# First block of a two-layer kernel: the adaptive layer's weighting on VectorE, projection first, and the second tile's mixing behind the first tile's queries

### What is the reference?

```python
def first_block(...):
    h = rmsnorm(x, g_mix[l])
    z = h @ w_in[l]                                  # 1024 x 4096
    ...
    a = pool_mixer(z_pool, ...) @ w_branch_pool[l]
    b = short_conv_mixer(z_c, z_b, z_v, ...) @ w_branch_conv[l]
    m = jax.nn.sigmoid(gate_a) * a + jax.nn.sigmoid(gate_b) * b
    x = x + m @ w_out[l]
    h2 = rmsnorm(x, g_ffn[l])
    x = x + peer_ffn(h2, w_q[l], sub_keys[l], expert_u[l], expert_v[l])
def peer_ffn(h, w_q, sub_keys, expert_u, expert_v):  # per block of 128 tokens
    q = (hb @ w_q).reshape(128, 8, 2, 128)           # 1024 x 2048
    s = jnp.einsum('thpc,hpkc->thpk', q, sub_keys)
    top_s, top_i = lax.top_k(s, 16)
    ...
    u = expert_u[idx]                                # 8 heads x 16 picks a token
    act = gelu(einsum('thkd,td->thk', u, hb))
    return jnp.einsum('thk,thkd->td', (gates * act), expert_v[idx])
def hybrid_layer(x, c, w_ada, b_ada, ...):           # second block
    mods = jax.nn.silu(c) @ w_ada + b_ada            # 1024 x 6144, one row
    shift1, scale1, gate1, shift2, scale2, gate2 = jnp.split(mods[:, None, :], 6, axis=-1)
    ...                                              # projections, RWKV, attention, output
    return x + gate2 * moe_ffn(...)                  # 32 experts, top 4
```

### What was edited?

The adaptive layer's weights are multiplied by the row on VectorE, eight operations over the four chunks of a part, and summed over the partitions by four matmuls of TensorE against ones, where there were 32. The stream begins with the first projection; the adaptive parts come behind z chunks 3, 6, 9, 12, 14 and 15. The first projection waits for the turned input block by block, and x is loaded in two halves. The branches, the output projection and the first queries are done for the first tile, with half of the second tile's branches between; the rest of its branches and its output projection come behind the first tile's queries. The second tile's norm and first queries come behind pick 1, and the queries of the other three pairs of heads between picks 3 and 13 (before: two pairs ahead of all picks, the last behind pick 6). Queries and keys have ring slots of their own among the five that hold no gathered rows. Selection of the next pair of heads starts at pick 9 (before: pick 2). On VectorE the table of reciprocal counts shrinks from 1024 to 64 columns.

```diff
-ADA_Z = 3
+ADA_AT = {3: 0, 6: 1, 9: 2, 12: 3, 14: 4, 15: 5}
...
-    seq = [("ada", g) for g in range(4)]
+    seq = []
     for n in range(N_Z):
         seq.append(("z", n))
-        if n % ADA_Z == ADA_Z - 1 and n // ADA_Z + 1 < N_PARTS:
-            seq += [("ada", 4 * (n // ADA_Z + 1) + g) for g in range(4)]
+        if n in ADA_AT:
+            seq += [("ada", 4 * ADA_AT[n] + g) for g in range(4)]
...
-G_SLOTS = (9, 10, 11, 0, 1, 2, 3)
-GB = len(G_SLOTS)
+Q_SLOTS = (0, 1, 3, 4, 0, 1, 3, 4)
+FREE = (0, 1, 3, 4, 2)
+G_SLOTS = tuple(sorted(set(range(SLOTS)) - set(FREE)))
+GB, NF = len(G_SLOTS), len(FREE)
...
+LOADS = list(range(C_Q + 2)) + [C_KEYS] + list(range(C_Q + 2, C_KEYS)) + list(range(C_MB, C_MOE))
+SELECT_AT, PIECES, EXP_PIECE = 9, 15, 9
+SECOND_AT = 1
+QUERIES_AT = {3: (1, 0), 5: (1, 1), 7: (2, 0), 9: (2, 1), 11: (3, 0), 13: (3, 1)}
...
-            sp.dma_start(xres[:], xd.rearrange("(a p) d -> p a d", p=P)).then_inc(loaded_x, 16)
-            for n in range(C_MOE):
-                if C_MB <= n < C_MB + N_GATHER:
-                    sp.wait_ge(chunk_done, n - NF + 1)
-                    if n == C_MB + N_FIRST:
-                        sp.wait_ge(v_done, PICKS - LEFT)
-                elif C_MB + N_GATHER <= n < C_MB + N_GATHER + GB:
+            for tt in range(TT):
+                sp.dma_start(xres[:, tt, :], xd[tt * P:(tt + 1) * P, :]).then_inc(loaded_x[tt], 16)
+            held = {}
+            for n in LOADS:
+                if C_MB + N_GATHER <= n < C_MB + N_GATHER + GB:
                     sp.wait_ge(v_done, PICKS - GB + (n - C_MB - N_GATHER) + 1)
-                elif n >= SLOTS:
-                    sp.wait_ge(chunk_done, n - SLOTS + 1)
+                elif slot_of(n) in held:
+                    sp.wait_ge(chunk_done, held[slot_of(n)] + 1)
+                if n == C_MB + N_FIRST:
+                    sp.wait_ge(v_done, PICKS - LEFT)
+                held[slot_of(n)] = n
...
-                dve.tensor_scalar(cb[:, k, :], ones[:, 0:32], stat_c[:, k:k + 1], None, ALU.mult).then_inc(cb_ready, 1)
-            dve.wait_ge(loaded_x, 32)
-            for tt in range(TT):
-                norm(tt, xn[:, tt, :], xres[:, tt, :])
-                scaled(tt, xn[:, tt, :], xres[:, tt, :]).then_inc(xn_ready[0], 1)
...
+            def ada_part(i):
+                first = AT["ada", 4 * i]
+                runs = ada_runs(i)
+                for g in range(4):
+                    dve.wait_ge(landed[slot_of(first + g)], uses(first + g))
+                if i >= 2:
+                    dve.wait_ge(chunk_done, AT["ada", 4 * (i - 2) + 3] + 1)
+                for k in range(KD):
+                    for a, b in runs:
+                        s0 = slot_of(first + a)
+                        src = ring[:, s0:s0 + b - a, k * CW:(k + 1) * CW]
+                        dst = ada_sum[:, i % 2, a:b, :]
+                        if k == 0:
+                            ins = dve.tensor_scalar(dst, src, stat_c[:, 0:1], None, ALU.mult)
+                        else:
+                            ins = dve.scalar_tensor_tensor(dst, src, stat_c[:, k:k + 1], dst, ALU.mult, ALU.add)
+                        if k < KD - 1:
+                            ins.then_inc(vec_step, 1)
+                            steps[0] += 1
+                        else:
+                            ins.then_inc(ada_summed, 1)
+                    if k < KD - 1:
+                        dve.wait_ge(vec_step, steps[0])
...
+            ada_part(1)
+            ada_rows(0)
+            ada_part(2)
             ada_rows(1)
-            ada_rows(2)
...
+            def gated(tt, ks):
+                ts = slice(tt * P, (tt + 1) * P)
+                for k in ks:
+                    dve.wait_ge(br_mm, KD * tt + k + 1)
+                    ab = psum[:, 2 + k % 4, 0:2 * P].rearrange("p (a t) -> p a t", a=2)
+                    ga = zT[:, 12 + k, ts]
+                    gb = zT[:, 20 + k, ts]
+                    dve.tensor_tensor(ga, ab[:, 0, :], ga, ALU.mult).then_inc(vec_step, 1)
+                    steps[0] += 1
+                    ordered(dve.tensor_tensor(gb, ab[:, 1, :], gb, ALU.mult))
+                    dve.tensor_tensor(mT[:, k, ts], ga, gb, ALU.add).then_inc(m_ready, 1)
+            def mixed_in(tt):
                 for m in range(N_O1 // 2):
                     if tt == 0:
                         dve.wait_ge(part_mm, m + 1)
                     else:
                         dve.wait_ge(chunk_done, C_O1 + 2 * m + 2)
                     cs = slice(2 * m * CW, 2 * (m + 1) * CW)
-                    dve.tensor_tensor(xres[:, tt, cs], psum[:, 2 + 2 * tt + m, :], xres[:, tt, cs],
+                    dve.tensor_tensor(xres[:, tt, cs], psum[:, 4 * tt + m, :], xres[:, tt, cs],
                                       ALU.add).then_inc(x_mid, 1)
                 dve.wait_ge(x_mid, (tt + 1) * (N_O1 // 2))
-                norm(tt, xn2[:, tt, :], xres[:, tt, :])
-                dve.wait_ge(loaded_rows, 32)
-                ordered(scaled(tt, xn2[:, tt, :], xres[:, tt, :]))
-                dve.tensor_tensor(h2[tt], xn2[:, tt, :], gffn, ALU.mult).then_inc(xn_ready[1], 1)
+                norm(tt, h2[tt], xres[:, tt, :])
+                dve.wait_ge(loaded_rows, 16)
+                ordered(scaled(tt, h2[tt], xres[:, tt, :]))
+                dve.tensor_tensor(h2[tt], h2[tt], gffn, ALU.mult).then_inc(xn_ready[1], 1)
+            gated(0, range(KD))
+            dve.wait_ge(mod_mm, N_PARTS)
+            mixed_in(0)
+            gated(1, range(4))
...
+            own = selection(0)
+            for _ in range(5):
+                next(own)
+            gated(1, range(4, KD))
+            for _ in own:
                 pass
             others = selections(range(1, TT * NPAIR))
             first = [started(attention(0)), started(mixer(0))]
             for c in range(PICKS):
                 dot(c)
+                if c == SECOND_AT:
+                    mixed_in(1)
                 if c >= SELECT_AT:
...
             def ada(i):
-                first = AT["ada", 4 * i]
-                for g in range(4):
-                    chunk(first + g)
+                pe.wait_ge(ada_summed, sum(len(ada_runs(j)) for j in range(i + 1)))
                 if i >= 2:
                     pe.wait_ge(ada_row, i - 1)
-                for k in range(KD):
-                    for g in range(4):
-                        last = pe.matmul(psum[32 * g:32 * g + 32, 6 + i % 2, 0:CW], cb[:, k, :], wide(first + g)[:, k, :],
-                                         start=(k == 0), stop=(k == KD - 1), skip_group_check=True)
-                        if k == KD - 1:
-                            last.then_inc(chunk_done, 1)
+                for g in range(4):
+                    pe.matmul(psum[32 * g:32 * g + 32, 6 + i % 2, 0:CW], ones[:, 0:32], ada_sum[:, i % 2, g, :],
+                              start=True, stop=True).then_inc(chunk_done, 1)
...
-            pe.wait_ge(cb_ready, KD)
-            ada(0)
             turn(0, xn)
-            pe.wait_ge(hT_ready[0], KD)
             for n in range(N_Z):
                 if n >= 4:
                     pe.wait_ge(z_out, n - 3)
                 channels(AT["z", n], hT, 2 + n % 4).then_inc(chunk_done, 1)
-                if n % ADA_Z == ADA_Z - 1 and n // ADA_Z + 1 < N_PARTS:
-                    ada(n // ADA_Z + 1)
-                    modulation(n // ADA_Z)
-            modulation(N_PARTS - 1)
+                if n in ADA_AT:
+                    ada(ADA_AT[n])
+                    if ADA_AT[n]:
+                        modulation(ADA_AT[n] - 1)
...
+            def branches(tt, ks):
+                ts = slice(tt * P, (tt + 1) * P)
+                for k in ks:
+                    pair = k // 4
+                    if tt == 0 and k % 4 == 0:
+                        chunk(C_BR + 2 * pair)
+                        chunk(C_BR + 2 * pair + 1)
+                    if tt or k >= 4:
+                        pe.wait_ge(m_ready, KD * tt + k - 3)
+                    elif k == 0:
+                        pe.wait_ge(z_out, N_Z)
+                    for b, act_in in ((0, aT), (1, cT)):
+                        w = slot(C_BR + 2 * pair + b).rearrange("p (k c) -> p k c", k=4)
+                        for q in range(4):
+                            last = pe.matmul(psum[:, 2 + k % 4, b * P:(b + 1) * P], w[:, q, (k % 4) * P:(k % 4 + 1) * P],
+                                             act_in[:, q, ts], start=(q == 0), stop=(q == 3))
+                            if tt and k == 4 and b == 0 and q == 0:
+                                last.then_inc(chunk_done, 1)
+                        if tt and k % 4 == 3 and b == 0:
                             last.then_inc(chunk_done, 1)
-                    if k % 4 == 3 and b == 0:
-                        last.then_inc(chunk_done, 1)
-                last.then_inc(br_mm, 1)
-            pe.wait_ge(m_ready, KD)
-            for tt in range(TT):
+                    last.then_inc(br_mm, 1)
...
```

(194 more changed lines are left out.)

66 lines of the change are left out of this document (24 added, 42 removed).

### Where does the old version spend its time?

One profiled execution on the slowest core, in us unless ns is written; L12 is line 12 of the kernel. 1 busy time (PEld: TensorE's weight loads), 2 busy tenths in 40 slices (PEclk: granted clock), 3 DMA queues, 4 the chain that ended last, 5 costly groups with the idle time before them and its releaser, 6 DMA issues.

```text
span 2169.6 us, 27055 instructions
## 1 busy us (share of the span) xinstructions
PE 1842.3 (85%) x10190; PEld 863.3 (40%) x10190; DVE 886.9 (41%) x1911; ACT 496.4 (23%) x1208; POOL 286.4 (13%) x284
## 2 busy tenths in 40 slices
PE   6999976666769988768967999999999999999997
PEld 4888841111116544317853333333333333333332
DVE  3102358888664877644443122212222222222222
ACT  1000133343334543433211111111111111111111
POOL 1000124444432443430000000000000000000000
PEclk9999996666569999878978999999999999999999
DMA  9883379999999999998205999999999999999993
GB/s 391 311 310 144 123 294 421 421 421 420 421 370 420 420 420 421 379 382 354 103 1 230 397 404 407 413 407 406 407 413 410 404 404 414 408 406 408 410 408 142
DMA packets 123381, 772.67 MB, mean 356 GB/s; under 512 B 12132, under 2 KB 12388, under 8 KB 45992
## 3 DMA queue, kind: packets, MB, share of 16 engines
q1 hardware_dynamic: 85776, 500.51, 57.4%
q0 software_dynamic: 36864, 268.45, 30.0%
q10 hardware_dynamic: 664, 2.66, 0.4%
HBM read 770.53 MB, written 1.05 MB: 356 GB/s over the span
## 4 chain that ended last, share of the span: by engine, by line
PE 66%; DMA 16%; DVE 10%; ACT 4%; issue 4%; POOL 0%; SPq 0%; DVEq 0%; ACTq 0%; PEldq 0%; POOLq 0%
PE psum L2091 21%; DMA ring<-in_expert_uv,arena 15%; PE psum L2123 10%; PE psum L1578 5%; PE psum L1706 4%; PE psum L2135 3%; PE psum L2096 3%; PE psum L1681 3%; DVE ring L1154 2%; PE psum L1829 2%; PE psum L2100 1%; PE psum L1663 1%; PE psum L1649 1%; PE psum L1595 1%; DVE arena L1530 1%
## 5 line engine op out<-in xcount | busy, mean ns | idle before, releaser
L1706 PE MATMUL psum<-ring,arena 64*64 64x512 f32 x2048 | 372.2, 816 | 167.3 <-ACT arena L768 166.8
L2091 PE MATMUL psum<-ring,arena 128*64 128x512 f32 x2048 | 448.2, 595 | 1.6 <-DVE arena L1502 1.6
L1154 DVE CUSTOM_DVE_ANT_0 ring<-ring,arena 128x1024 f32<-128x1024 f32 x256 | 311.9, 1225 | 161.6 <-DMA ring<-in_expert_uv,arena 158.6
L642 POOL DMA_INDIRECT ring<-in_expert_uv,arena x256 | 276.3, 1079 | 670.4 <-PE psum L1706 404.1
L2091 PEld LDWEIGHTS psum<-ring,arena 128*64 128x64 f32 x2048 | 144.8, 137 | 300.5 <-issue 300.5
L1706 PEld LDWEIGHTS psum<-ring,arena 64*64 64x64 f32 x2048 | 67.0, 162 | 422.1 <-ACT arena L768 407.0
L2123 PE MATMUL psum<-ring,arena 128*64 128x512 f32 x1024 | 226.8, 595 | 3.1
L1523 DVE TENSOR_SCALAR arena<-psum 128x512 f32<-128x512 f32 x32 | 22.1, 692 | 457.1 <-PE psum L2100 457.1
L1534 DVE TENSOR_TENSOR arena<-arena,psum 128x1024 f32<-128x1024 f32 x64 | 75.3, 1218 | 251.1 <-PE psum L2135 251.1
L928 ACT ACTIVATE arena<-arena 128x512 f32<-128x512 f32 x32 | 20.2, 630 | 584.5 <-DVE arena L1523 584.5
L2123 PEld LDWEIGHTS psum<-ring,arena 128*64 128x64 f32 x1024 | 73.0, 137 | 136.3 <-issue 136.3
(11 more groups left out here) (350 smaller groups left out, 1716.3 us busy)
## 6 DMA issues: line engine op xcount, KB each, us to landing
ring<-in_w_gate_up SPq DMA_DIRECT2D x256, 1024.0 KB, 9.5
ring<-in_w_down SPq DMA_DIRECT2D x128, 1024.0 KB, 7.1
ring<-in_stream SPq DMA_DIRECT2D x91, 1024.0 KB, 9.5
ring<-in_expert_uv,arena POOLq DMA_INDIRECT x256, 12.8
mats<-in_mats ACTq DMA_DIRECT2D x1, 1152.0 KB, 10.2
xres<-in_x SPq DMA_DIRECT2D x1, 1024.0 KB
arena<-in_rows ACTq DMA_DIRECT2D x2, 512.0 KB, 7.0
out<-xres SPq DMA_DIRECT2D x2, 512.0 KB, 2.6
```

What stands on the lines that cost most here:

```text
L642: pool.indirect_dma_start(ring[:, G_SLOTS[b], :], None, expert_uv, bass.IndirectOffsetOnAxis(peer_i[:, tt, k:k + 1], 0)).then_inc(row_in[b ...
L1154: dve.tensor_tensor_reduce(u, u, h2[tt], 1.0, 0.0, ALU.mult, ALU.add, peer_h[:, tt, k:k + 1]).then_inc(dot_done, 1)
L1706: last = pe.matmul(psum[o:o + 64, 6 * tt + h, :], diag[rows, c % 4, :], rows_of[b][rows, 1, h * 512:(h + 1) * 512], start=(k == 0), stop=( ...
L2091: last = pe.matmul(psum[CAP * h:CAP * h + CAP, gu, :], x, w[:, at:at + 512], start=(kt == 0), stop=False, skip_group_check=True)
```

### How long did it take before?

| what | value |
|---|---|
| time, three runs | 2173.09 us median, 2170.72 to 2176.41 |
| profiled execution | 2171.44 us, span 2169.6 us |
| PE busy | 1842.3 us (85%) |
| DVE busy | 886.9 us (41%) |
| DMA over the span | 772.67 MB, mean 356 GB/s |
| DVE scalar_tensor_tensor, 128x256 f32 (L1017) | 480 ns |
| DVE tensor_tensor, 128x1024 f32 (L1055) | 1225 ns |
| first load of a weight chunk used by PE (L1595) | 20.57 us |
| last matmul of the first projection ends | 162.4 us |

### Did it help?

Change in run time: -1.2%.

The changed kernel took 2147.24 us (median of 4 runs, 2144.93 to 2151.31), the kernel before 2174.75 us beside it (4 runs, 2170.72 to 2177.97). The ratio is 0.9876 with a 95% interval of 0.9852 to 0.9901, 27.5 us by the medians. The profiled executions lie at the two near ends of their ranges (2151.31 and 2171.44 us), so the traces show 20.2 us of span and not 27.5.

What follows compares the result with a forecast made beforehand. It took TensorE to bound the kernel up to the picks and DMA from 350 us. The projection's and first gather's earlier start, less what is lost among the picks, left about 25 us: 2173 - 25 = 2148 us, range 2130 to 2164.

Steps and rivals of the forecast that it cites:

- What bounds it: Up to the picks TensorE, 50.00 of 50 us busy at 100 to 150 us; from 350 us DMA, at 421 GB/s.
- The projection's own gain: First projection, ahead of the picks: earlier start and cheaper adaptive parts end it some 20 to 23 us earlier.
- its terms (11 and 9 to 10 us): First projection: 11 us from starting earlier, 9 to 10 us from five later adaptive parts made cheaper on TensorE.
- a cold start: Start of the first projection: 3 us taken off the gain of starting at about 16 us instead of 30.30.
- VectorE's price: Adaptive layer: some 8 x 1.3 us a part on VectorE, into idle time, except a few us behind the last.
- The first gather: Start of the gathers: near 215 us, 40 us earlier, some 20 us of it from second-tile work moved off the path.
- What is given back: Between picks 1 and 13: second tile's queries, three pairs, keys and picks now stand there; pick 13 ends near 312 us.
- the seven slots: Slots for gathered rows, among the first picks: they fill in 18 us.
- the 49 us of queries: Between picks 1 and 13: TensorE's work for the second tile's queries and three pairs, about 7.4 + 6 x 6.9 us.
- How much is given back: DMA-bound stretch: of the 40 us earlier first gather, a gain of about 25 us lasts, carried to the end.
- The way to the other side: First picks: TensorE falls to clock 0.64, queries cost some 35 us more, time 2183 us; slower given 0.03.
- a first term: The first projection ending some 20 to 23 us earlier.

Runs made afterwards that it cites:

- the first half alone: Whole change with the second tile's work and the queries put back where the kernel before has them; 2146.07 us, ratio 0.9851 to the kernel before.

### Why was the prediction right in its total, and wrong in what carries it?

The prediction gave 2148 us (2130 to 2164); 2147.24 us was measured. The main cause is this: with the adaptive layer's multiplications on VectorE and the projection ahead of them, TensorE ends the first projection 31.6 us earlier, by which everything behind it moves earlier. With that half alone the kernel took 2146.07 us (ratio 0.9851, 0.9824 to 0.9879), and with the reorder of the second tile's work alone it took 2181.01 us beside 2178.02 us before (ratio 1.0012, 0.9993 to 1.003).

- **What bounds it: right.** TensorE bounds the kernel up to the picks and DMA bounds the picks. From 350 to 600 us DMA moves 421 GB/s in both kernels, and a shift ahead of that stretch is carried through the second block: its experts start 21.4 us earlier in the trace.
- **The projection's own gain: mis-sized.** The prediction said that it ends 20 to 23 us earlier, of which its terms (11 and 9 to 10 us) add up to 20 or 21; it was 31.6 us (162.4 to 130.9). By the traces that is 15.6 us of an earlier start (14.67 us, was 30.30), less 1.1 us for slower first chunks, 15.1 us from five adaptive parts of 0.57 us where they were 3.59, and 1.9 us of a step of the adaptive layer that has moved behind the projection's end, so not all of it is won. No run separates the earlier start from the cheaper parts. The start was foretold right (16 us), but 3 us were taken off it for a cold start, and the first four chunks took 28.80 us against 4 x 6.91 = 27.6, so 1.2. The nearest row of the kernel before, its first adaptive part, has 6.24 us for 3.59, so 2.65. The granted clock stands at 1.00 in both places, so no row shows a slower clock there. The larger miss is the adaptive part: four matmuls were priced at 1.7 us, as if each took the whole array, and they cost 0.57 us. The row for that stood in the old trace: 64 records of the adaptive layer in 3.59 us, or 0.45 us for eight, where 32 records of the projection take 6.91 us. The Trainium skill, TensorEngine Tiling (Array Packing), section Theoretical Speedup, has up to 4x where the small dimension is 32 or less; by that rule the trace agrees, with 0.056 against 0.216 us a record in the old form, about 3.85x, and 0.071 in the new short one, 3.0x.
- **VectorE's price: right.** The eight operations of an adaptive part cost 10 us (54.9 + 5.0 us for six parts), 1285 ns for one over 1024 columns, for a foretold 1.3 us. TensorE waited for them 0.4 us, once.
- **The first gather: right in kind, short in size.** Foretold 40 us earlier at 215 us, measured 47.8 us earlier at 206.6. Of that the reorder has 22.1 us, for a foretold 20: with the first half alone the first gather comes at 228.7 us, 25.7 us earlier.
- **What is given back: right in mechanism.** The prediction said that the second tile's queries and those of three pairs of heads now stand among the first 14 picks and that the seven slots fill meanwhile. With the sums of those pairs' queries cut to an eighth the kernel took 2131.25 us, 16 us less, and the DMA engines moved 422 GB/s from 250 to 300 us where the whole change moves 280. The prediction had pick 13 and what stands ahead of it done near 312 us; pick 13 ended at 296.8 us and the queries and scores behind it at 307.2. From the first gather that is 100.6 us for a foretold 97, as the 49 us of queries took 52.0 (9.32 and six of 7.11).
- **How much is given back: mis-sized, and this offset the first miss.** In the stretch that DMA binds the prediction had the whole change 25 us ahead, and the 80th gather goes out 25.7 us earlier (449.71 us, was 475.40). But the terms of the prediction left the reorder 2 to 5 us of that (25 less 20 to 23), and it leaves nothing that can be measured: with or without it 28 gathers are issued at 320 us and 38 at 345 us, and without it the 80th gather goes out at 448.26 us. The burst of picks behind the last queries starts 8.1 us earlier (308.64 us, was 316.70) and is seven picks further. A gather takes 2.56 us where DMA binds, so that is 7 x 2.56 = 18 us, together 26 us. In the kernel without the reorder the same burst starts 26.0 us earlier (290.67 us) with the pick number unchanged. The 5.6 us between 31.6 and 26.0 went, in that kernel, mainly into the branches by tile (29.0 us of matmuls for 27.9), into the one step of the adaptive layer that now stands behind the projection's end (1.89 us and a wait of 1.16), and into the first queries at a granted clock of 0.81 (9.04 us for 7.41).
- **The way to the other side: did not come.** It had TensorE at a clock near 0.64 for all 49 us of queries. The clock did fall, and only for a part of them: the second tile's first queries took 9.32 us at a granted clock of 0.79, the six behind them 7.11 us each at 0.99.

So it is luck that the total came within 1 us: a first term 9 to 12 us too small was offset by a few us too many for the reorder and by losses that were left out. The kernel before, too, took 2174.75 us beside the change and not 2173, so that the gain was 27.5 us for a foretold 25.

### What carries over to other kernels?

An earlier start of a transfer-bound stretch is worth only what the engine that feeds its buffers can follow. Count the work of that engine up to the point where transfers bind for good. Moving it from ahead of the first transfer to between the first ones leaves that point where it was (22.1 us earlier at the first gather, no gather more at 320 us). Taking it away moves that point: 31.6 us less up to the projection's end brought the 80th gather 27.1 us forward, and some 36 us less among the first picks, with the queries cut short, another 21.5, with DMA full from 250 us. And price a new small instruction by the row of its own shape: the matmuls of 32 columns cost a quarter to a third of what the full array's row says.

### What did the runs show of the hardware that was not expected?

TensorE's granted clock fell at the first picks of the changed kernel, ahead of the second tile's queries, and came back among the picks. The windows around its wait for the first gathered rows (columns as above):

```profile
209.50:215.00 5.50, 0.32 (x5) 0.15 (x8) 1.23 (x2) 0.84 (x3) 4.28 (x5) 0.99 1.00 411
215.00:224.50 9.50, 5.79 (x24) 2.03 (x24) 8.54 (x14) 3.50 (x7) 2.99 (x3) 0.50 1.01 425
224.50:234.00 9.50, 9.31 (x64) 9.12 (x64) 5.08 (x9) 0.12 (x1) 0.00 (x0) 0.79 0.96 385
234.00:242.00 8.00, 4.44 (x24) 1.78 (x24) 0.56 (x2) 5.44 (x16) 0.94 (x1) 0.80 0.48 169
242.00:260.00 18.00, 16.79 (x87) 12.91 (x84) 1.23 (x2) 1.07 (x2) 2.81 (x3) 0.99 0.82 300
```

TensorE was nearly idle from 209.5 to 215 us (0.32 us busy). In the next 9.5 us the granted clock was 0.50, its lower level of 1.2 GHz, then 0.79 on the mean of the second tile's first queries, which took 9.32 us where the first tile's took 7.43 at 1.00. From 242 us it was 0.99 again, although picks stand between the queries. The cost is about 2 us there, 1 us in the eight transposes ahead of them, and nearly 2 us in the two picks at 238.69 us (3.64 us, where the next two took 1.88). A wait alone does not tell: in the kernel before TensorE waited 2.38 us ahead of its first queries and they took 7.41 us at 1.00, and with the first half of the change alone it waited 2.37 us at the same point and they took 9.04 us at 0.81. The Trainium skill, TensorE: Matmul & The Clock Gate, Part 1, calls the throttled state the default, at 1.2 GHz, and says that activity releases it to 2.4 GHz; by that rule the trace agrees, with 0.50 behind the nearly idle stretch and 0.99 behind the dense one.
